# Delta rule's 32-row chunks as 32x32 TensorE tiles, a compression cut into four pieces, and a new order of pieces

### What is the reference?

```python
def second_block(x, ...):                        # x: 1 x 256 x 1024
    for l in range(DEPTH):                       # DEPTH = 2
        h = x @ w_cols
        ...
        o_gla = _gla_mixer(gq, gk, gv, gg, galr, ...)
        o_rwkv = _rwkv7_mixer(rr, rk, rv, ...)   # the delta rule
        o_nsa = _nsa_mixer(h_nsa, pos, nsa_pos_k[l], nsa_pos_v[l],
                           nsa_wk1[l], nsa_wk2[l], nsa_wv1[l], nsa_wv2[l])
        mix = jnp.concatenate([o_gla, o_rwkv, o_nsa], axis=-1) @ w_out[l]
        x = _layer_norm(DEEPNORM_ALPHA * x + mix, ln1_w[l], ln1_b[l])
        ffn = (jax.nn.silu(x @ ffn_w_gate[l]) * (x @ ffn_w_up[l])) @ ffn_w_down[l]
        x = _layer_norm(DEEPNORM_ALPHA * x + ffn, ln2_w[l], ln2_b[l])

def _nsa_mixer(h, pos, pos_k, pos_v, wk1, wk2, wv1, wv2):
    ...
    k_cmp = _compress(kc, pos_k, wk1, wk2)       # wk1: 2048 x 256, wk2: 256 x 64
    v_cmp = _compress(vc, pos_v, wv1, wv2)
    ...
```

### Which lines change?

The five matrices that are zero outside the diagonal chunks (`N8`, `A8`, `Ao16`, `Ao32`, `Ak`) and the inverse `P1` are held as 128x32 per head, each chunk's 32x32 square on its own 32 partitions, instead of as 128x128. Each product of a head is four matmuls of 32x32 tiles, one for each chunk, instead of one over 128 rows; the transposes become matmuls with a 32x32 identity. `Rb` and `Rk` stay 128x128. The passes that move results out of PSUM read 128x128 for four heads instead of 128x512. The compression's 32 matmuls and the loads of their weights are four pieces (`nj`) on TensorE instead of one (`nc` 0). The strings of `WEAVE` are new for all four engines in both stages.

```diff
--- before.py
+++ after.py
@@ -41,28 +41,28 @@
 WEAVE = {
     "b0": (
-        "rrrrrkkghhtmkrrrrghgghkrhnlthtrtshsrlhhhrhrhlsrhhrrhshhhshsrsrhhsrhhrhsnnrsrnrnsnrnurvsrruusrvsruvnrvurv"
...
+        "rrrrrrgtrkhrhkhgrggkhhkhlntrtthsrslrhhshhhrsrlrhrrhshhrhsrhhhrshrhrshrhnnrsrnsrsnnsuknvrrruusrvsruvrnnrnrn"
...
     "b1": (
...
@@ -2358,6 +2358,16 @@
     return (same & m).astype(np.float32)
 
 
+def by_chunks(m):
+
+    return np.concatenate([m[32 * c:32 * c + 32, 32 * c:32 * c + 32] for c in range(4)]).astype(np.float32)
+
+
+def chunk_rows(c):
+
+    return slice(32 * c, 32 * c + 32)
+
+
 def pe_to_tm(e, K, ring, name, src, need):
 
     b = K.bank(e, ring, name)
@@ -2409,9 +2419,9 @@
 
 
     def __init__(self, K, at, G):
-        m3 = lambda i: K.area(at + 512 * i, 512, j=4, t=128)
-        self.M = {n: m3(i) for i, n in enumerate(("N8", "A8", "Ao16", "Ao32", "Rb", "Rk", "Ak"))}
-        self.P1 = m3(7)
+        m3 = lambda i, t: K.area(at + 512 * i, 4 * t, j=4, t=t)
+        self.M = {n: m3(i, 128 if n[0] == "R" else 32) for i, n in enumerate(("N8", "A8", "Ao16", "Ao32", "Rb", "Rk", "Ak"))}
+        self.P1 = m3(7, 32)
         self.N2 = self.A4 = self.Zt = self.M["N8"]
         self.A2 = self.Td = self.M["A8"]
         self.TAV, self.TA, self.AV = (K.area(at + 4096 + o, w) for o, w in ((0, 512), (0, 256), (256, 256)))
@@ -2445,9 +2455,10 @@
         self.by_block = [DeltaBlock(K, OVER + 4608 * i, K.rows[:, 256 * i:256 * i + 256]) for i in range(2)]
         self.Pt, self.Q = (K.area(1024 * i, 1024, k=2, c=4, v=128) for i in range(2))
         self.St = K.area(OVER + 9216, 1280, k=2, c=5, v=128)
-        self.msk = {n: K.const(a, lambda I, a=a: block_mask(*a), 128, area) for n, a in
-                    (("N8", (8, "up")), ("A8", (8, "low")), ("Ao16", (16, "join")), ("Ao32", (32, "join")),
-                     ("Ak", (32, "up")), ("Rb", (32, "incl")), ("Rk", (32, "incl")))}
+        self.msk = {n: K.const(a, lambda I, a=a: block_mask(*a), 128, area) for n, a in (("Rb", (32, "incl")), ("Rk", (32, "incl")))}
+        self.msk.update({n: K.const(("chunk", *a), lambda I, a=a: by_chunks(block_mask(*a)), 32, area) for n, a in
+                         (("N8", (8, "up")), ("A8", (8, "low")), ("Ao16", (16, "join")), ("Ao32", (32, "join")), ("Ak", (32, "up")))})
+        self.i32 = K.const("i32", lambda I: by_chunks(np.eye(128)), 32, area)
         self.c32 = K.const("c32", lambda I: (np.arange(128)[:, None] // 32 == np.arange(4)[None, :]), 4, area)
         self.m32 = K.const("m32", lambda I: np.broadcast_to((np.arange(256) % 32 != 0)[None, :], (128, 256)), 256, area)
         self.c20 = K.const("c20", lambda I: np.full((128, 1), 10 * math.log(2.0)), 1, area)
@@ -2534,7 +2545,7 @@
                 "g": some("gp", 3) + [("gl", 0)], "h": some("ga", 3) + [("gt", 0), ("gd", 0), ("gx", 0), ("gx", 1)]
                 + [("ge", (n, s)) for n, s in level_order()] + some("gO", 3),
                 "l": some("np", 3),
-                "n": [("nq", 0)] + some("nqT", 2) + [("nk", a) for a in self.nk] + [("nc", 0), ("nd", 0), ("nc", 1), ("nc", 2)] + some("nS", 3),
+                "n": [("nq", 0)] + some("nqT", 2) + [("nk", a) for a in self.nk] + [("nc", 0)] + some("nj", 4) + [("nd", 0), ("nc", 1), ("nc", 2)] + some("nS", 3),
                 **self.A_.chains("A", "uv"),
                 "m": some("ms", 2) + [("out", (0, 0)), ("out", (1, 0)), ("nA", 0), ("nA", 1), ("nL", 0), ("nL", 1)]
                 + ln_pieces(self.stage, [[("out", (0, 1))], [], [], [], [("out", (1, 1, 0))], [("out", (1, 1, 1))], [], []])}
@@ -2590,9 +2601,15 @@
     return b[:, :].rearrange("p (j t) -> p j t", j=4)
 
 
+def small(b):
+    return b[:, 0:128].rearrange("p (j t) -> p j t", j=4)
+
+
 def each(e, b, lhs, rhs):
     for j in range(4):
-        ins = e.mm(b[:, 128 * j:128 * j + 128], lhs[:, j, :], rhs[:, j, :], True, True)
+        for c in range(4):
+            r = chunk_rows(c)
+            ins = e.mm(b[r, 32 * j:32 * j + 32], lhs[r, j, :], rhs[r, j, :], True, True)
     return ins
 
 
@@ -2771,7 +2788,11 @@
             for m in names:
                 e.wait_ge(*K.at("decayed", (s, m)))
             for j in range(2):
-                ins = e.mm(b[:, 128 * j:128 * j + 128], x[rows, j, ts], y[rows, j, ts], True, True)
+                if n > 2:
+                    ins = e.mm(b[:, 128 * j:128 * j + 128], x[rows, j, ts], y[rows, j, ts], True, True)
+                for c in range(4 if n < 3 else 0):
+                    r, t = chunk_rows(c), slice(128 * tb + 32 * c, 128 * tb + 32 * c + 32)
+                    ins = e.mm(b[r, 32 * j:32 * j + 32], x[rows, j, t], y[rows, j, t], True, True)
             ins.then_inc(*e.up("summed", (s, "rm", tb, n, p)))
     elif what == "ri":
         tb, n = i
@@ -2801,7 +2822,9 @@
             each(e, b, M[o], V.P1).then_inc(*e.up("summed", key((n, "r6"))))
             b = K.bank(e, RB, key((n, "tr")))
             for j in range(4):
-                ins = e.tr(b[:, 128 * j:128 * j + 128], V.P1[:, j, :])
+                for c in range(4):
+                    r = chunk_rows(c)
+                    ins = e.mm(b[r, 32 * j:32 * j + 32], V.P1[r, j, :], T.i32[r], True, True)
             ins.then_inc(*e.up("summed", key((n, "tr"))))
         else:
             b = K.bank(e, RB, key((n, "r7")))
@@ -2818,13 +2841,16 @@
                 e.wait_ge(*K.at("evicted", (s, "rtm", m)))
             for h in range(4):
                 c = head_cols(h)
-                e.mm(b[:, c], V.P1[:, h, :], T.Atm[:, tb, c], True, True)
-                ins = e.mm(b[:, 256 + c.start:256 + c.stop], M["Ak"][:, h, :], T.Vtm[:, tb, c], True, True)
+                for r in map(chunk_rows, range(4)):
+                    e.mm(b[r, c], V.P1[r, h, :], T.Atm[r, tb, c], True, True)
+                for r in map(chunk_rows, range(4)):
+                    ins = e.mm(b[r, 256 + c.start:256 + c.stop], M["Ak"][r, h, :], T.Vtm[r, tb, c], True, True)
         else:
             e.wait_ge(*K.at("evicted", (s, "ru", tb, 0)))
             for h in range(4):
                 c = head_cols(h)
-                ins = e.mm(b[:, c], V.P1[:, h, :], V.AV[:, c], True, True)
+                for r in map(chunk_rows, range(4)):
+                    ins = e.mm(b[r, c], V.P1[r, h, :], V.AV[r, c], True, True)
         ins.then_inc(*e.up("summed", (s, "ru", tb, n)))
     elif what == "rG":
         b = K.bank(e, RB, (s, "rG", i))
@@ -2945,7 +2971,7 @@
         m, dst = {0: (1, V.A2), 1: (4, V.A4), 3: ((3, "r6"), V.Zt), 5: ((5, "r6"), V.Zt)}.get(n, (None, None))
         if m:
             e.wait_ge(*K.at("summed", key(2 if m == 1 else m)))
-            e.cp(dst, four(K.psum(key(m)))).then_inc(*e.up("evicted", key(m)))
+            e.cp(dst, small(K.psum(key(m)))).then_inc(*e.up("evicted", key(m)))
     elif what == "ru" and i[1] == 0:
         name = (s, "ru") + i
         e.wait_ge(*K.at("summed", name))
@@ -3076,7 +3102,7 @@
         for p in range(2):
             name = (s, "rm", tb, n, p)
             e.wait_ge(*K.at("summed", name))
-            b = K.psum(name)[:, 0:256].rearrange("p (j t) -> p j t", j=2)
+            b = K.psum(name)[:, 0:256 if n > 2 else 64].rearrange("p (j t) -> p j t", j=2)
             for o in R_PRODUCTS[n][2]:
                 ins = e.tt(M[o][:, 2 * p:2 * p + 2, :], b, bc(T.msk[o], 2), MUL)
             if n == 0 and p == 1:
@@ -3084,20 +3110,20 @@
             else:
                 ins.then_inc(*e.up("evicted", name))
         if n == 0:
-            e.tt(V.P1, M["N8"], bc(K.ident, 4), ADD).then_inc(*e.up("begun", (s, tb)))
+            e.tt(V.P1, M["N8"], bc(T.i32, 4), ADD).then_inc(*e.up("begun", (s, tb)))
     elif what == "ri":
         tb, n = i
         key = lambda m: (s, "ri", tb, m)
         if n == 0:
             e.wait_ge(*K.at("summed", key(2)))
-            e.cp(V.N2, four(K.psum(key(2)))).then_inc(*e.up("evicted", key(2)))
+            e.cp(V.N2, small(K.psum(key(2)))).then_inc(*e.up("evicted", key(2)))
         elif n in (3, 5):
             e.wait_ge(*K.at("summed", key((n, "tr"))))
-            e.cp(V.Td, four(K.psum(key((n, "tr"))))).then_inc(*e.up("evicted", key((n, "tr"))))
+            e.cp(V.Td, small(K.psum(key((n, "tr"))))).then_inc(*e.up("evicted", key((n, "tr"))))
         else:
             m = {1: 3, 2: 5}.get(n, (n, "r7"))
             e.wait_ge(*K.at("summed", key(m)))
-            e.tt(V.P1, V.P1, four(K.psum(key(m))), ADD).then_inc(*e.up("evicted", key(m)))
+            e.tt(V.P1, V.P1, small(K.psum(key(m))), ADD).then_inc(*e.up("evicted", key(m)))
     elif what == "ru" and i[1] == 1:
         name = (s, "ru") + i
         e.wait_ge(*K.at("summed", name))
@@ -3367,26 +3393,25 @@
         pe_turn(e, K, GB, (s, "nqT"), T.q, i, [K.at("roped", (s, "nq"))])
     elif what == "nk":
         pe_turn(e, K, GB, (s, "nkT", i), T.k2.rearrange("p t g e d -> p t (g e d)"), 0, [K.at("copied", (s, "k2", i))])
-    elif what == "nc":
-        if i == 0:
-            b = [K.bank(e, GB, (s, "nc", 0, a)) for a in range(2)]
```

(59 more changed lines are left out.)

### Where does the old version spend its time?

One profiled execution on the slowest core, in us unless ns is written; L12 is line 12 of the kernel. 1 busy time (PEld: TensorE's weight loads), 2 busy tenths in 40 slices (PEclk: granted clock), 3 DMA queues, 4 the chain that ended last, 5 costly groups with the idle time before them and its releaser, 6 DMA issues.

```text
span 1969.3 us, 32100 instructions
## 1 busy us (share of the span) xinstructions
PE 1907.4 (97%) x12336; PEld 1671.1 (85%) x12336; DVE 1495.8 (76%) x2676; ACT 1126.8 (57%) x2091; POOL 351.6 (18%) x335
## 2 busy tenths in 40 slices
PE   7999999999999999989999999899999999889998
PEld 6888887888888888879888999687888998678887
DVE  7976785888768867877887689778666899677665
ACT  5654566565546545665655463666554564756554
POOL 3521000512212211004221011001222020002212
PEclk9999999999999999999999999999999999999999
DMA  7655543366565555423665542135655351335552
GB/s 267 199 181 194 163 139 126 107 196 192 178 196 187 187 185 174 150 70 112 226 190 175 191 165 82 68 110 168 191 175 186 115 173 34 106 104 182 185 182 83
DMA packets 88712, 309.77 MB, mean 157 GB/s; under 512 B 9840, under 2 KB 11632, under 8 KB 88176
## 3 DMA queue, kind: packets, MB, share of 16 engines
q1 hardware_dynamic: 88272, 305.03, 47.8%
q10 hardware_dynamic: 288, 2.69, 0.4%
HBM read 306.63 MB, written 1.05 MB: 156 GB/s over the span
## 4 chain that ended last, share of the span: by engine, by line
PE 88%; DVE 5%; ACT 4%; POOL 1%; DMA 1%; issue 1%; SPq 0%; ACTq 0%; DVEq 0%; POOLq 0%
PE ps L174 87%; ACT scratch L188 2%; PE ps L179 2%; DVE scratch L199 1%; POOL rows L199 1%; DMA ring<-in_w 1%; DVE w_lo L199 1%; ACT scratch L225 1%; DVE stats L216 0%; ACT w_hi L188 0%; DVE scratch L205 0%; DVE scratch L211 0%; DVE x L199 0%; DVE scratch L226 0%; DMA x<-in_x 0%
## 5 line engine op out<-in xcount | busy, mean ns | idle before, releaser
L199 DVE TENSOR_TENSOR w_lo<-ring,w_hi 128x1024 fp32r<-128x1024 f32 (+3 forms) x573 | 697.3, 1225 | 296.7 <-ACT w_hi L188 293.6
L174 PE MATMUL ps<-h,w_hi 128*128 128x512 f32 (+1 forms) x2912 | 891.3, 367 | 18.1 <-DVE w_lo L199 9.0
L188 ACT ACTIVATE w_hi<-ring 128x1024 fp32r<-128x1024 f32 (+3 forms) x573 | 586.5, 1030 | 468.4 <-PE ps L174 456.0
L174 PE MATMUL ps<-h,w_lo 128*128 128x256 f32 x2512 | 704.6, 280 | 0.0
L174 PEld LDWEIGHTS ps<-h,w_hi 128*128 128x128 f32 x2912 | 524.3, 190 | 117.1 <-issue 18.4
L174 PEld LDWEIGHTS ps<-h,w_lo 128*128 128x128 f32 x2512 | 477.5, 190 | 0.0
L174 PE MATMUL ps<-f,w_hi 128*128 128x512 f32 (+1 forms) x1444 | 417.1, 356 | 1.0 <-DVE f L199 1.0
L174 PE MATMUL ps<-f,w_lo 128*128 128x256 f32 x1184 | 330.8, 279 | 0.0
L174 PEld LDWEIGHTS ps<-f,w_hi 128*128 128x128 f32 x1444 | 254.5, 189 | 43.3 <-issue 1.6
L199 POOL TENSOR_TENSOR f<-f_work,f 128x256 fp32r<-128x256 f32 x132 | 176.6, 1338 | 579.5 <-ACT f L188 579.4
L174 PEld LDWEIGHTS ps<-f,w_lo 128*128 128x128 f32 x1184 | 223.7, 189 | 0.1
(11 more groups left out here) (156 smaller groups left out, 1924.9 us busy)
## 6 DMA issues: line engine op xcount, KB each, us to landing
ring<-in_w SPq DMA_DIRECT2D x518, 512.0 KB, 4.2
ring<-in_w SPq DMA_DIRECT2D x48, 384.0 KB, 3.7
ring<-in_w SPq DMA_DIRECT2D x16, 396.0 KB, 3.4
ring<-in_w SPq DMA_DIRECT2D x8, 256.0 KB, 4.8
stage_consts<-in_ctwo ACTq DMA_DIRECT2D x1, 1346.0 KB, 6.4
stage_consts<-in_cthree ACTq DMA_DIRECT2D x1, 1283.0 KB, 5.7
x<-in_x SPq DMA_DIRECT2D x4, 256.0 KB, 6.5
scratch<-in_m SPq DMA_DIRECT2D x1, 1024.0 KB, 10.8
```

Source lines behind the costliest of these rows:

```text
L174: return self.e.matmul(out, lhsT, rhs, start=start, stop=stop, skip_group_check=free)
L188: return self.e.activation(out, x, func, **k)
L199: return self.e.tensor_tensor(out, a, b, op)
```

### How long did it take before?

| | before |
|---|---|
| median of 3 runs | 1979.71 us (1976.81 to 1980.85) |
| the profiled execution's own time | 1971.09 us |
| its span in the profile | 1969.3 us |
| TensorE matmul, busy | 1907.4 us (97%) |
| TensorE weight loads, busy | 1671.1 us (85%) |
| VectorE, busy | 1495.8 us (76%) |
| ScalarE, busy | 1126.8 us (57%) |
| share of the chain that ended last | TensorE 88%, VectorE 5%, ScalarE 4% |

### What was expected?

The prediction took TensorE to bound the kernel and nearly bound the second block. TensorE's work 4, waits behind the squares 6 and compression 3 sum to 13 us, less a little for tile-shape changes: 1968 us, range 1945 to 1990.

### Faster or slower?

New time over old: 0.996, so close to no change.

| | before | after |
|---|---|---|
| median | 1975.19 us (1969.93 to 1983.47, 20 runs) | 1970.37 us (1960.15 to 1976.68, 20 runs) |
| ratio to before, 95% interval | | 0.996 (0.9947 to 0.9972), about 8 us less |
| the profiled execution's own time | 1971.09 us | 1971.04 us |
| TensorE matmul, busy | 1907.4 us | 1893.4 us |
| VectorE, busy | 1495.8 us | 1476.2 us |

The medians differ by 4.8 us and the means by 7.5; the ratio's interval stands for 5.5 to 10.5 us.

The account below looks back on a forecast made before the run.

Parts of the forecast that it names:

- TensorE's work: In the rewritten products, 67 us of matmuls become 1,088 small ones taking 63 us: 4 us saved.
- both prices: TensorE's rewritten matmuls: 67 us for the old records taken away, 29 ns a record for the 2,176 small ones.
- 29 us of idle time: TensorE idles 14.6 us over 180 us of the second block; with a like first block, about 29 us.
- VectorE: Shorter passes: some 20 us less work in both blocks, ScalarE about 5; TensorE's waits behind small squares shrink by 6.
- The order: The new order of pieces itself was counted as zero.
- The compression: Ahead of its matmuls TensorE idled 5.2 us; in four pieces, other work can fill those gaps: 3 us saved.
- The way to the other side: Small matmuls at 38 ns a record or more, paced by instructions: 16 us added, 6 back, about 1990 us; slower 0.28.

### Why the direction and the time were right, and most of the sizes were not

**What made the kernel 8 us faster.** The small squares alone, with all pieces in the old order, took 12.9 us off (ratio 0.9935; 10 to 16 by its interval). The new order of pieces put about 9 us back (0.9981 against 0.9935, both with small squares and the compression in one place). The compression in four pieces took 4 us off again (0.996 against 0.9981). The profiles, one execution of each, show smaller differences of the same signs in the two stages: 444.5 us before, 438.9 with the small squares alone, 441.5 with the new order as well, 440.6 with the four pieces too. So the signs are surer than the sizes. The forecast of 1968 us, 12 under a time before of 1979.7, came from a sum in which errors cancelled, so it came this close by luck.

**TensorE's work: both prices were wrong.** The forecast took 67 us of matmuls away and put 63 us back, 4 us saved. The rows show 56 us away: the 128x128 group fell by 36.8 us, the 128x64 group by 11.8, the one on 64 rows by 5.5, the transposes by 2.1. A transpose is one record and not two, and each was counted as two. Put back were 31 us, not 63: a small record took 14 ns, where 29 were estimated between half and all of the 38 ns of a wider one. So by these groups the term is 25 us and not 4. TensorE's own busy time, in which overlaps count once, fell by less (18.5 us in the two stages), as other groups took longer: the matmuls of 128x128 weights and 256 columns, for one, 23.9 us and not 21.9. The Trainium skill's page "TensorEngine Tiling (Array Packing)", section "Key Properties", says that different tiles can load weights and multiply in parallel. The trace agrees: 13.5 ns a record, of 196 ns each.

**The step that failed most: a microsecond off TensorE was taken as a microsecond off the time.** TensorE's busy time in the two stages fell by 18.5 us and its idle time rose by 14.6. With the small squares in the old order it was 18.3 and 12.7. The forecast reasoned from an engine busy for 165 of 180 us; after the change its work waits for others. It also counted on 29 us of idle time in the two stages, where there were 21.1. Followed back over the whole of `b0`, the chain of waits was TensorE's for 76% of the time before and 53% after; over `b1` 71% and 53%. The chain of waits between 1215 and 1250 us, in the first stretch of squares, shows it, before and then after:

```profile
by line: PE ps L174 51.4%; DVE scratch L199 24.7%; ACT scratch L188 9.1%; DVE scratch L226 6.8%; ACT scratch L225 3.1%; DVE scratch L205 1.8%; issue 1.6%; DVE scratch L206 1.3%; PE ps L179 1.3%
```

```profile
by line: PE ps L174 38.9%; DVE scratch L199 23.1%; DVE scratch L235 10.3%; ACT scratch L188 9.7%; issue 6.9%; ACT L188 3.7%; PE ps L179 3.1%; DVE scratch L205 1.8%; ACT scratch L225 1.7%; DVE scratch L226 1.1%; DVEq L150 0.1%
```

TensorE's share fell by 11 points; VectorE (its four lines) went from 34.6 to 36.3%, and "issue" from 1.6 to 6.9%. These are windows at equal times in two differently ordered kernels, and the second kernel's stage began 8.6 us later, so they show the kind of bound and not its size.

**VectorE: the work was right, its share on the path too small.** The forecast was 20 us less work for VectorE and 5 for ScalarE; it was 19.6 and 5.2. The forecast let 6 us of this count. With 11.8 us of passes without use added to the inversion the kernel took 7.3 us more (3 to 11 by the intervals), 60%. If that share held for the 19.6 us taken away, they would be worth some 12 us; this is an estimate. No run took one engine's saving alone, so how the 12.9 us of the small squares divide between TensorE and the passes is not shown.

**The order was counted as zero and costs 9 us.** With the old large squares it costs 4 us too, although the four pieces are in it. Which of its moves costs the time is not shown.

**The compression: right.** Forecast 3 us, measured 4 (1 to 8). TensorE's idle time ahead of these matmuls fell from 5.2 to 2.5 us; in the new order with the compression in one piece it was 4.4.

**The way to the other side was half real.** The forecast feared that instructions and not columns set the pace, at 38 ns a record. With every small matmul issued twice the kernel took 43 us more for 31 us of work and ran its small records at 30 ns each, at a granted clock of 0.92 as at 0.50. With as much work added as 68 wide matmuls (32 us of TensorE's busy time in either run) it took 16 us more. In the changed kernel itself the limit shows only as 4.5 us more of "issue" waits (1.1 to 5.6). The Trainium skill's page "Runtime: NRT & Kernel Launch", section "Instruction fetch mechanics", says that each sequencer fetches its instructions in blocks of 256 while it executes, and that this cost is mostly hidden. The trace agrees on the blocks (13 packets for 3,327 instructions, stops after 128 or 255 records) and not on hidden: 27.2 us of such waits in the doubled kernel. That it is the supply is inferred from this pattern and from the wide matmuls that made the waits vanish; no run changed the supply alone. The clock differed between those two runs as well (0.95 and 0.96 in the two stages with every small matmul twice, 1.00 and 0.99 with the wide ones), so part of the difference may be the clock's.

**What stays open.** Kernels with small squares ran at a mean clock of 0.988 against 0.9915, and `b1` at 0.96 against 0.99. At 0.96, 8% of the 229.7 us are at 1.2 GHz, 14 us more than before. Where TensorE is the bound that could cost up to 7 us. The stages ahead of the change, with identical work, took 1118.9 us at a clock of 1.00 in one profile and 1127.5 us at 0.99 in the other, so such a cost is plausible. But no run changed the clock alone: with wide matmuls added it came back to 0.992 together with more work.

### What carries over to other kernels?

When a product is cut into tiles, count instructions as well as columns: short bursts ran at 13.5 ns a record, a steady stream at 30, and wide matmuls between the bursts hide the difference. An engine that is busy for 95% of a stage gives little beyond the next engine's chain, so ask what waits when it is quicker: here 16 us less on TensorE and 21 us less on VectorE gave 13 us. An order of pieces is a change with a price of its own, and is measured apart from the work that it orders.

### What did the runs show of the hardware?

Four 32x32 tiles on different partitions, used in turn, let f32 records (weights and matmul) follow each other every 13.5 ns; the 128x128 records that they replaced took 128 ns each (36.8 us for 288). In long runs of such records, with each matmul issued twice, TensorE stopped for 1.6 to 2.2 us around runs of 128, 255 and 127, for up to 2.6 us elsewhere, and 10 us held 334 to 356 of them at a granted clock of 0.92 as at 0.50. TensorE's granted clock was 0.83 from 1650 to 1680 us in `b1` of the changed kernel, amid small matmuls and waits, and 0.50 from 1680 to 1690 us in the doubled one; in the like stretch of the changed kernel's `b0`, from 1220 to 1260 us, it stayed at 1.00. The mean went from 0.988 to 0.992 when one wide matmul stood ahead of each group.
